# Operand planes of a two-block transformer kernel placed at unequal offsets in SBUF

**Profile.** The page is one execution under the profiler, slowest core; times in us unless marked ns, Lnnn a source line. Parts: engine busy times, 40 slices in busy tenths (PEclk is TensorE's granted clock), DMA queues, the critical chain, the costliest instruction groups (busy, mean ns, idle before and its releaser), DMA issues.

```text
span 2699.5 us, 51384 instructions
## 1 busy us (share of the span) xinstructions
PE 2645.3 (98%) x22052; PEld 2606.7 (97%) x22052; DVE 1844.0 (68%) x2592; ACT 1248.4 (46%) x1943; POOL 331.5 (12%) x526
## 2 busy tenths in 40 slices
PE   7999999999999999999999999999999999999998
PEld 7888889999999999999999999999999999999998
DVE  6666568877777777787888667776877644444444
ACT  5556655544433444445444443334554443444443
POOL 2110101111121111231000001110211000000001
PEclk9999999999999999999999999999999999999999
DMA  6433345678788887886444568886768656555553
GB/s 204 137 106 103 118 148 173 205 267 269 263 293 278 277 270 262 272 285 207 152 147 155 188 225 279 273 279 217 256 208 273 219 192 191 195 188 190 187 186 126
DMA packets 500084, 571.22 MB, mean 212 GB/s; under 512 B 26704, under 2 KB 473424, under 8 KB 499856
## 3 DMA queue, kind: packets, MB, share of 16 engines
q1 hardware_dynamic: 467968, 463.76, 52.6%
q0 software_dynamic: 31600, 103.80, 11.9%
q10 hardware_dynamic: 288, 0.36, 0.1%
HBM read 565.77 MB, written 2.54 MB: 211 GB/s over the span
## 4 chain that ended last, share of the span: by engine, by line
PE 86%; DVE 7%; ACT 4%; issue 1%; DMA 1%; POOL 0%; SPq 0%; DVEq 0%; ACTq 0%
PE ps L704 27%; PE ps L705 27%; PE ps L706 26%; DVE wl L1811 3%; ACT wh L1301 2%; PE ps L1002 1%; PE ps L833 1%; DMA raw<-in_w_in 1%; DVE nx L1915 1%; DVE lr L2007 1%; ACT lp L1476 0%; PE ps L806 0%; PE ps L858 0%; PE ps L859 0%; PE ps L671 0%
## 5 line engine op out<-in xcount | busy, mean ns | idle before, releaser
L1811 DVE TENSOR_TENSOR wl<-raw,wh 128x1024 fp32r<-128x1024 f32 (+1 forms) x894 | 1058.9, 1200 | 577.0 <-ACT wh L1301 572.7
L1301 ACT ACTIVATE wh<-raw 128x1024 fp32r<-128x1024 f32 (+1 forms) x894 | 883.2, 1030 | 606.1 <-PE ps L706 587.8
L704 PE MATMUL ps<-xs,wh 128*128 128x256 f32 x2880 | 811.3, 282 | 5.8 <-DVE xs L1892 5.8
L705 PE MATMUL ps<-xs,wh 128*128 128x256 f32 x2880 | 799.4, 278 | 0.0
L706 PE MATMUL ps<-xs,wl 128*128 128x256 f32 x2880 | 796.7, 277 | 0.0
L704 PEld LDWEIGHTS ps<-xs,wh 128*128 128x128 f32 x2880 | 539.9, 187 | 7.6 <-DVE wl L1811 5.8
L705 PEld LDWEIGHTS ps<-xs,wh 128*128 128x128 f32 x2880 | 545.0, 189 | 1.0 <-issue 1.0
L706 PEld LDWEIGHTS ps<-xs,wl 128*128 128x128 f32 x2880 | 539.5, 187 | 0.0
L704 PE MATMUL ps<-xx,wh 128*128 128x258 f32 (+3 forms) x1840 | 530.2, 288 | 3.7 <-DVE xx L1894 3.7
L705 PE MATMUL ps<-xx,wh 128*128 128x258 f32 (+3 forms) x1840 | 522.3, 284 | 0.0
L706 PE MATMUL ps<-xx,wl 128*128 128x258 f32 (+3 forms) x1840 | 522.3, 284 | 0.0
(11 more groups left out here) (378 smaller groups left out, 2753.2 us busy)
## 6 DMA issues: line engine op xcount, KB each, us to landing
raw<-in_w_in SPq DMA_DIRECT2D x118, 1024.0 KB, 5.3
ada_raw<-in_w_ada POOLq DMA_DIRECT2D x384, 256.0 KB, 4.8
raw<-in_w_gate SPq DMA_DIRECT2D x44, 1024.0 KB, 6.5
raw<-in_w_up SPq DMA_DIRECT2D x44, 1024.0 KB, 7.1
raw<-in_w_ffn_gate SPq DMA_DIRECT2D x44, 1024.0 KB, 5.2
raw<-in_w_ffn_up SPq DMA_DIRECT2D x44, 1024.0 KB, 5.3
raw<-in_w_down SPq DMA_DIRECT2D x32, 1024.0 KB, 6.0
raw<-in_w_ffn_down SPq DMA_DIRECT2D x32, 1024.0 KB, 5.4
```

The lines of the kernel that those rows point to most:

```text
L704: pe.matmul(dst, h[:, c, o:o + w], x[:, 0, k, g.t0:g.t1], start=(k == 0), stop=False)
L705: pe.matmul(dst, h[:, c, o:o + w], x[:, 1, k, g.t0:g.t1], start=False, stop=False)
L1301: act.activation(wh[i % NS][:, part], raw[i % NR][:, part], ACT.Copy).then_inc(s_hi, 1)
L1811: dve.tensor_tensor(wl[i % NS][:, part], raw[i % NR][:, part], wh[i % NS][:, part].bitcast(F32), ALU.subtract).then_inc(s_lo, 1)
```

**Old kernel.**

| | value |
|---|---|
| time, median of three runs | 2700.2 us |
| the profiled execution's own time | 2700.86 us |
| its span | 2699.5 us |
| PE busy | 2645.3 us, 98%, 22052 matmuls |
| DVE busy | 1844.0 us, 68% |
| ACT busy | 1248.4 us, 46% |
| mean busy share of the DMA, from 0 us and from 700 us of the windows | 0.62, 0.83 |
| granted TensorE clock | 0.995 over the span |

**Task.**

```python
proj = h @ w_in[l]                                   # second block, 11264 columns
a_b, a_c, a_x, q, f_logit, i_in, g_out, gate_a, gate_b = jnp.split(proj, split_idx, axis=-1)
y_a = (a_b * causal_depthwise_conv(a_c * a_x, conv_w[l])) @ w_conv_out[l]
...
y_b = o.reshape(b, s, D_HGRN_V).astype(x.dtype) @ w_hgrn_out[l]
merged = jax.nn.sigmoid(gate_a) * y_a + jax.nn.sigmoid(gate_b) * y_b
x = x + gt_m * (merged @ w_o[l])
h2 = rmsnorm_2(x, norm_ffn_g[l]) * (1.0 + sc_f) + sh_f
ff = (jax.nn.silu(h2 @ w_ffn_gate[l]) * (h2 @ w_ffn_up[l])) @ w_ffn_down[l]
...
# first block
return (jax.nn.silu(gc) * u) @ w_down
```

**Modification.** The two planes of a tile no longer start at the same place modulo 256. xs has its high plane at 192 and its low plane at 0; hid has 64 and 128; conv 192 and 64; oo 64 and 192. The planes are kept apart by 16 or 32 more words each, and the starts of hid and oo move by 128 bytes. The tiles raw_ffn and raw_mix, which share the space of hid, move with it. The weights' tiles and xx stay where they are. The same instructions are issued; only addresses differ.

```diff
@@ -27,6 +27,7 @@
 GRID = 64
 SLAB = 2048
 ROW_BYTES = 256
+HID_PLANE = HALF * 256 + 16
 
 ORDER = "q0 m0 k0 v0 q1 m1 k1 v1 m2 q2 k2 v2 m3 q3 k3 v3".split()
 
@@ -335,7 +336,7 @@
         wl = [sb(f"wl{i}", [P, SLAB], F32R) for i in range(NS)]
         xoff = cursor[0]
         xx = sb("xx", [P, 2, KD, T], F32R)
-        xs, _ = at("xs", [P, 2, KD + 1, SEQ], F32R, row_home(xoff, wh_off + 64))
+        xs, _ = at("xs", [P, 2, (KD + 1) * SEQ + 16], F32R, row_home(xoff, wh_off + 64))
         hoff = cursor[0]
         H = sb("H", [P, KD, T])
         cst = sb("cst", [P, NCONST])
@@ -390,17 +391,17 @@
         assert off <= mla_end
 
         raw_in, _ = at("raw_in", [P, 2, KD, T], F32R, limit // 32 * 32 - 8 * KD * T)
-        ffn_home = row_home(arena, wh_off + 64)
-        raw_ffn = [at(f"raw_ffn{i}", [P, 2, 8, T], F32R, ffn_home + (2 + 22 * i) * SEQ * 4)[0] for i in range(2)]
-        raw_mix, _ = at("raw_mix", [P, 2, 6, T - Q0], F32R, ffn_home + 2 * HALF * SEQ * 4)
+        ffn_home = row_home(arena, wh_off - 64)
+        raw_ffn = [at(f"raw_ffn{i}", [P, 2, 8, T], F32R, ffn_home + (2 * SEQ + i * HID_PLANE) * 4)[0] for i in range(2)]
+        raw_mix, _ = at("raw_mix", [P, 2, 6, T - Q0], F32R, ffn_home + 2 * HID_PLANE * 4)
         cursor[0] = ffn_home
-        hid = sb("hid", [P, 2, HALF, SEQ], F32R)
+        hid = sb("hid", [P, 2, HID_PLANE], F32R)
         gct = [sb(f"gc{i}", [P, SEQ]) for i in range(NGC)]
 
         cursor[0] = mix_home = row_home(arena, wh_off + 64)
-        conv = sb("conv", [P, 2, 8, SEQ], F32R)
-        cursor[0] = oo_home = row_home(cursor[0], wh_off + 64)
-        oo = sb("oo", [P, 2, 8, SEQ], F32R)
+        conv = sb("conv", [P, 2, 8 * SEQ + 32], F32R)
+        cursor[0] = oo_home = row_home(cursor[0], wh_off - 64)
+        oo = sb("oo", [P, 2, 8 * SEQ + 32], F32R)
         cu = sb("cu", [P, 2, SEQ])
         cy = sb("cy", [P, 2, SEQ])
         mid = cursor[0]
@@ -420,7 +421,15 @@
         cu2 = sb("cu2", [P, 2, SEQ])
         cy2 = sb("cy2", [P, 2, SEQ])
 
-        OPERAND = {X0: xx, XS: xs, XQ: cqx, XKV: ckvx, XB: xb, XHID: hid, XOC: conv, XOH: oo}
+        OPERAND = {X0: xx, XQ: cqx, XKV: ckvx, XB: xb}
+        PLANED = {XS: xs, XHID: hid, XOC: conv, XOH: oo}
+
+        def chunk(x, h, c):
+            return x[:, h, c * SEQ:(c + 1) * SEQ]
+
+        def moving(g, h, k):
+            return chunk(PLANED[g.operand], h, k) if g.operand in PLANED else OPERAND[g.operand][:, h, k, g.t0:g.t1]
+
         NORM_DST = [xx, cqx, ckvx, xb, xx, xx]
         NORM_T0 = [0, Q0, 0, Q0, Q0, Q0, 16, 16]
         NORM_D = [D, 512, 256, 1024, 1024, D, D, D]
@@ -455,7 +464,7 @@
             return H[:, i, NORM_T0[n]:T]
 
         def norm_dst(n, h, i):
-            return NORM_DST[n][:, h, i, NORM_T0[n]:T] if n < N_MIX2 else xs[:, h, i, :]
+            return NORM_DST[n][:, h, i, NORM_T0[n]:T] if n < N_MIX2 else chunk(xs, h, i)
 
         def norm_gain(n, i):
             if n == N_MIX2:
@@ -680,7 +689,6 @@
 
             def gemm(key, ready=None):
                 g = GEMMS[key]
-                x = OPERAND[g.operand]
                 n = g.t1 - g.t0
                 for j, b in enumerate(g.banks):
                     if g.use[j] > 1:
```

More of the change, by code:

```diff
@@ L703, in gemm @@
                             dst = ps[g.banks[j]][0:w, 0:n]
-                            pe.matmul(dst, h[:, c, o:o + w], x[:, 0, k, g.t0:g.t1], start=(k == 0), stop=False)
-                            pe.matmul(dst, h[:, c, o:o + w], x[:, 1, k, g.t0:g.t1], start=False, stop=False)
-                            m = pe.matmul(dst, l[:, c, o:o + w], x[:, 0, k, g.t0:g.t1], start=False, stop=end)
+                            pe.matmul(dst, h[:, c, o:o + w], moving(g, 0, k), start=(k == 0), stop=False)
+                            pe.matmul(dst, h[:, c, o:o + w], moving(g, 1, k), start=False, stop=False)
+                            m = pe.matmul(dst, l[:, c, o:o + w], moving(g, 0, k), start=False, stop=end)
                             if c == nk - 1 and j == len(g.tiles) - 1:
@@ L1659, in ffn @@
                                 act.wait_ge(s_slab, done((b, "down", 0, 7)))
-                            act.activation(hid[:, 0, 2 * g + j, :], gct[u % NGC][:, :], ACT.Copy).then_inc(s_hidh, 1)
+                            act.activation(chunk(hid, 0, 2 * g + j), gct[u % NGC][:, :], ACT.Copy).then_inc(s_hidh, 1)
                     for g in range(8):
@@ L1703, in hgrn @@
                     act.wait_ge(s_hdve, event(H_DVE, "mu", p))
-                    act.activation(oo[:, 0, 2 * p + n, :], hQ[:, n, :], ACT.Copy).then_inc(s_ohh, 1)
+                    act.activation(chunk(oo, 0, 2 * p + n), hQ[:, n, :], ACT.Copy).then_inc(s_ohh, 1)
                 yield
@@ L1750, in scalar_program @@
                     act.wait_ge(*last_use(("ab", p), j))
-                    act.activation(conv[:, 0, 2 * p + j, :], cy[:, j, :], ACT.Copy).then_inc(s_och, 1)
+                    act.activation(chunk(conv, 0, 2 * p + j), cy[:, j, :], ACT.Copy).then_inc(s_och, 1)
             lanes.drain("hgrn")
@@ L1758, in merged_split @@
                     act.wait_ge(s_mg, c + 1)
-                    act.activation(xs[:, 0, c, :], merged[:, c, :], ACT.Copy).then_inc(s_mgh, 1)
+                    act.activation(chunk(xs, 0, c), merged[:, c, :], ACT.Copy).then_inc(s_mgh, 1)
             for gs in [(g,) for g in range(6)] + [(6, 7)]:
@@ L2256, in ffn @@
                             dve.wait_ge(s_hidh, u + 1)
-                            dve.tensor_tensor(hid[:, 1, 2 * g + j, :], gc[:, :], hid[:, 0, 2 * g + j, :].bitcast(F32), ALU.subtract).then_inc(s_hidl, 1)
+                            dve.tensor_tensor(chunk(hid, 1, 2 * g + j), gc[:, :], chunk(hid, 0, 2 * g + j).bitcast(F32), ALU.subtract).then_inc(s_hidl, 1)
                     if b == 2 and f == 0:
@@ L2353, in hgrn @@
                     dve.wait_ge(s_ohh, 2 * p + n + 1)
-                    dve.tensor_tensor(oo[:, 1, 2 * p + n, :], hQ[:, n, :], oo[:, 0, 2 * p + n, :].bitcast(F32), ALU.subtract).then_inc(s_ohl, 1)
+                    dve.tensor_tensor(chunk(oo, 1, 2 * p + n), hQ[:, n, :], chunk(oo, 0, 2 * p + n).bitcast(F32), ALU.subtract).then_inc(s_ohl, 1)
                 yield
@@ L2420, in vector_program @@
                     dve.wait_ge(s_och, c + 1)
-                    dve.tensor_tensor(conv[:, 1, c, :], y, conv[:, 0, c, :].bitcast(F32), ALU.subtract).then_inc(s_ocl, 1)
+                    dve.tensor_tensor(chunk(conv, 1, c), y, chunk(conv, 0, c).bitcast(F32), ALU.subtract).then_inc(s_ocl, 1)
             lanes.drain("hgrn")
@@ L2427, in merged_low @@
                 dve.wait_ge(s_mgh, c + 1)
-                dve.tensor_tensor(xs[:, 1, c, :], merged[:, c, :], xs[:, 0, c, :].bitcast(F32), ALU.subtract).then_inc(s_mgl, 1)
+                dve.tensor_tensor(chunk(xs, 1, c), merged[:, c, :], chunk(xs, 0, c).bitcast(F32), ALU.subtract).then_inc(s_mgl, 1)
             def merged_split():
```

**Estimate beforehand.** TensorE was taken to bound the kernel where the change acts. xs -17 us, hid +1 and conv with oo +1 summed to -15 us, taken as -13 for coarse stamps: 2687 us, range 2660 to 2730 us.

**Effect.** New time over old: 1.0116, so slower.

The kernel after takes 2731.45 us, the one before 2700.34 us in the runs beside it. The ratio is 1.0116, 95% interval 1.0099 to 1.0134: 31 us slower.

A forecast was written before the change was run, and what follows sets the result against it.

The forecast's parts named there:

- a cost for each meeting: xs, hid, conv, oo: triple sums two high-plane/wh meetings and one low-plane/wl, by distance; -17, +1, +1 us.
- the calibration: Up projection chunks, from two-digit stamps: 345 ns per triple at 192, 365 at 0, 355 at 64, 350 at 128.
- The forecast's four costs: One meeting of moving plane and weights, by distance: f(64) 110.7 ns, f(192) 117.7, f(0) 119.7, f(128) 123.7.
- The rival: xs, hid, conv and oo: moving plane's own place alone sets cost; +19, +12, +1 us, 2732 us; slower had chance 0.35.

**Why the prediction was wrong.**

- **Main cause.** Below, a triple is the three matmuls wh with the high plane, wh with the low plane, wl with the high plane; places are in bytes modulo 256, with the high weights wh at 128 and the low weights wl at 64. The kernel before had the one arrangement, out of sixteen for the two planes, in which the matmuls nearly always settle at 346.7 ns per triple: both planes at 192, 64 bytes above the high weights, the low weights 64 bytes below them. The change left it in all four tiles. xs (planes at 192 and 0) and hid (64 and 128) then average 353.2 and 353.4 ns, conv (192 and 64) 352.4, oo (64 and 192) 358.2. Over 4544 triples, on an engine that is busy for 98% of the span, that is 30.7 us of the 32.0 us that the trace gained (19.1 in xs, 9.4 in hid, 2.2 in the two others), and the kernel went from 2700.34 to 2731.45 us. With xs's low plane moved alone the kernel lost 18.6 us of it (ratio 1.0069, 1.0054 to 1.0084).

- **What the prediction had right.** TensorE bounds the kernel where the change acts, nothing but the cost of a matmul changes, all of that lies on the path to the end, and placement modulo 256 matters by several ns per triple.

- **The step that failed: a cost for each meeting.** The forecast of 2687 us took a triple as a sum of three costs, one for each moving plane and the weights loaded under it, each a function of their distance alone. It gave 339 ns for xs and 346 for hid, that is -17 and +1 us; they measured 353.2 and 353.4 ns, +19.1 and +9.4 us. conv and oo, put at +1 us, measured +2.2. The costs do not add. With xs's planes at 192 and 0 and the low weights wl moved up by 64 bytes, high plane to high weights (64) and low plane to low weights (128) had the distances of the kernel before, all that the sum counted; the second matmul fell from 121.1 to 115.1 ns and the third rose from 114.6 to 120.0, and the triple stayed at 353.4. A missing cost between a plane and the weights does not mend the sum: over all sixteen pairs of places, run on different tiles, the low plane at 192 in place of 0 saves 6.5 ns when the high plane is at 192 and at most 0.4 when it is elsewhere. And the same addresses run at two speeds: conv (192 and 64) took 353.3 ns per triple until four small matmuls came between and 346.7 after them, and so did xs at its old place in the kernel before. Many placements settle at 346.7, 353.3 or 360 ns, steps of 6.7 ns, which at the granted clock of 1.00 (2.4 GHz) is 16 cycles. My reading is that the three matmuls settle into a common rhythm, in which an improvement at one of them is given back at another.

- **The step before it: the calibration.** The forecast's four costs were solved from one product of the first block's up projection, whose tile xx moves on by 64 bytes with every chunk (128 input rows, two triples). Its chunk at 192 took 345 ns per triple and the one at 0 took 365. The coarse stamps are not what failed: by starts to the nanosecond the chunks at 192, 0, 64 and 128 took 347, 360.5, 354.5 and 354.5 ns, and the same sum still gives xs 342. But that product began right after four small matmuls of another job. Another product of the same tiles, some 190 us earlier and without such a break before it, reads otherwise. First matmuls of chunk 5 (at 192), its second triple, chunk 6 (at 0), its second, chunk 7, in the timeline of the kernel before:

```profile
671.03 0.28 PE L704 MATMUL ps<-xx,wh 128*128 128x256 f32 x1
...
671.38 0.28 PE L704 MATMUL ps<-xx,wh 128*128 128x256 f32 x1
...
671.75 0.28 PE L704 MATMUL ps<-xx,wh 128*128 128x256 f32 x1
...
672.10 0.28 PE L704 MATMUL ps<-xx,wh 128*128 128x256 f32 x1
...
672.46 0.28 PE L704 MATMUL ps<-xx,wh 128*128 128x256 f32 x1
```

  The chunk at 192 takes 0.72 us here, 360 ns per triple, and the chunk at 0 takes 0.71 us, 355 ns. The order of the two has turned round. Of the 21 such products, chunk 5 takes 359 to 360 ns per triple in 18 and about 347 in three: the one used, one with four such small matmuls shortly before that chunk, and the first of all. Over all 21 a triple takes 353.9 ns. What was read as a price of each place was one of two states of a cycle; comparing two products would have shown it. Equal planes kept at 0, 64 or 128 throughout, as one run had them, took 354.3, 353.3 and 353.4 ns.

- **The rival had the number, not the reason.** The forecast's strongest way to a slower kernel, 2732 us, charged each moving plane by its own place: 19 us for xs, 12 for hid, 1 for the rest; measured 19.1, 9.4 and 2.2. That its total came within 1 us was luck, as its mechanism fell. With weights and activations all shifted by 64 bytes the time did not change (ratio 1.0002, 0.9992 to 1.0011), while wl moved alone took hid, which had not moved, from 346.8 to 353.3 ns. It also put xs with both planes at 0 at 365 ns, where 354.3 was measured. What it shares with the truth is only that every place but the old one is worse.

- **Inequality itself** was the other suspect: the change is the first to set the planes apart. It is not needed for the loss. With equal planes at other places the kernel is as slow, 2733.78 us (ratio 1.0117) beside 1.0116 for the change.

- **Weight loads and running matmuls.** With only wl moved by 64 bytes (and xx behind it, which these products do not read), a triple of hid went from 346.8 to 353.3 ns: where the weights lie bears on when the matmuls start. The page "TensorE: Matmul & The Clock Gate" of the Trainium skill, section "Step-by-step: what each phase is for", says that TensorE has two independent SBUF read ports and that loading the next weights "doesn't steal SBUF read bandwidth from the running matmul". Taken alone, that gives the place of the weights no price and leaves the kernel at 2700 us. The measurement decides: the two are not independent in time here, whether or not they share bandwidth.

- **Other engines.** In the kernel before, the 174 triples of hid during which VectorE, ScalarE and GpSimd were all idle took 346.6 ns, against 346.7 for all; in the kernel after 183 such triples took 353.2, against 353.4. So these engines do not make the difference. The page "SBUF — State Buffer" of the Trainium skill, section "Who interferes with whom", says that PE never waits on anyone; as far as these three engines go, the trace agrees. What is left is TensorE's own two streams, the moving operand and the weights; that is a conclusion from what was ruled out and from the run with wl moved.

- **Open.** Whether the delay arises in SBUF or inside TensorE is not shown. A matmul of 256 columns takes 115.6 ns on average where the triples run quickest, 277 cycles at 2.4 GHz, about one column a cycle; 16 cycles are then the time of about 16 float32 columns, 64 bytes of a partition. That would suit two streams that have to keep apart in the four 64-byte quarters of 256 bytes, which is an estimate from the size of the steps and was not tried by itself. The distance between wh and wl was run at two values only, with two pairs of planes at the second, so a better arrangement than 346.7 ns may exist.

**What to carry to other kernels.**

When TensorE is saturated, look at the distance between matmul starts, not at the busy share: 2 ns in 115 was the whole result here. Operand addresses modulo 256 were worth 2 to 4% of this float32 matmul stream, but the cost belongs to the whole cycle of matmuls and weight loads, so measure a complete arrangement in its steady state; do not build it up from single costs, and do not read it from a stretch in which the places change. If one arrangement is already good, moving any member of it, the weights included, needs a run.

**What the runs showed of the hardware that was not expected.**

- Steady triples of 256-column matmuls (wh with the high plane, wh with the low, wl with the high) cluster at 346.7, 353.3 and 360 ns, 16 cycles apart, and a steady pattern repeats within a nanosecond or so over hundreds of matmuls. Some placements run through longer cycles: xs with its planes at 128 and 64 alternates between 369 and 351 ns in its last products.
- The same placement can hold two speeds: conv with its planes at 192 and 64 took 353.3 ns per triple until four unrelated matmuls came between, then 346.7 until the end of that product. In the kernel before, xs with both planes at 192 took 353 or 354 ns for some 30 us, and 346 or 347 after four such matmuls.
- Moving only the low weights by 64 bytes slowed activations that had not moved by 6.5 ns per triple; moving everything by 64 bytes changed nothing.
- Of the sixteen pairs of places, the worst was 128 for the high plane and 64 for the low one, at 359.9 ns, 3.8% over the best; the kernel with four of the pairs took 2755.43 us.
